# Latent attention: weighted sums from split operands over four gathered query tiles, the next head's first scores ahead of its value projection, low parts reordered

## The chip, the cores and the metric

The kernel is one program on one core of a Trainium2 chip. The metric is the device time of one execution in microseconds. TensorE multiplies matrices into PSUM banks, VectorE and ScalarE work on PSUM and on-chip buffers, GpSimd on on-chip buffers alone, and SyncE issues transfers. Each engine runs its own list of instructions in order; semaphores order the engines against each other.

## The reference

Four layers on one sequence of 1024 positions of width 1024: gated linear attention, dilated windowed attention, differential attention, and multi-head latent attention (MLA). The change touches the last. For each of eight heads, after queries, keys and values have been projected from small normalised latents:

```
sc = (q_nope @ k_nope.T + q_pe @ k_pe.T) * scale        # 1024 x 1024 for each head
p  = softmax(sc, axis=-1)
o  = p @ v                                              # head size 128
...
o = o.reshape(b, s, MLA_WIDTH) * silu(z)
return o @ w_out
```

There is no mask: every query sees all 1024 keys. All is float32. To use the fast product of TensorE, the kernel splits most operands in two, a high part (fp32r, the rounded value) and a low part (the rest), and forms a product as high x high + high x low + low x high: three fp32r products in place of one float32 product.

## The kernel before

`build` runs one phase after another; each phase is a block in which every engine has its own list. Weights pass through the whole program as a stream of 512 KB slots: SyncE loads a slot into `w_raw`, GpSimd splits it into `w_hi` and `w_lo` (`split_slot`, L108 and L110), TensorE uses it and signals `slot_done`. There are two buffers, so the slot of head h+2 is split once the projections of head h are over.

`mla_phase` first computes the rotated parts of all queries (four pairs of heads), then walks through the eight heads. A head has eight tiles of 128 queries. On TensorE, all in PSUM: `at` has two banks of 1024 columns for the scores of even and odd tiles; the same two take the projections of q and k between heads. `pj` has two more: `pj[:,0]` (`v_bank`) takes the value projection, its transpose, and then the transposed probabilities of each tile; `pj[:,1]` (`out`) takes the weighted sums.

The order on TensorE within a head (L2292 to L2310): scores 0, transposes of the values, scores 1, transposes of tile 0's probabilities; then for each tile n the scores of n, the sum of tile n-2 (`output`, L2287) and the transposes of tile n-1 (`turn_p`, L2279); at the end the next head's projections: q before the sum of tile 6, k between the last transposes and the last sum, the value projection after it. Then the next head's scores 0. The scores of a tile are ten fp32r products of 128x512 (L2258 to L2263). The sum of a tile is eight float32 products of 128x128, v against transposed p, which the trace shows as 16 records.

For each tile VectorE takes the row maximum (L2414) and scales it (L2416); ScalarE takes the exponential with its row sum (L2353); VectorE takes the reciprocal (L2408) and multiplies the probabilities by it (L2410); TensorE transposes them; ScalarE copies the bank to `pt` (L2364). At a head's end ScalarE casts the high parts of q and k (L2337, L2341), VectorE subtracts the low parts (L2396, L2400), and multiplies the head's output into the gate `o_t` (L2422). ScalarE copies the projected values (L2343), and their transpose (L2357). Here GpSimd has only the weight split, once a head.

Of the kernel before, what the change touches and what calls it, by code (L numbers as in the profile page):

```python
# [27 lines left out]
P = 128  # L28
# [2142 lines left out]
def mla_phase(nc, g):  # L2171
# [5 lines left out]
    with ExitStack() as ctx:  # L2177
        sb = lambda n, shape, dt=F32: ctx.enter_context(nc.sbuf_tensor("mla_" + n, shape, dt))
        q_hi, q_lo, k_hi, k_lo = (g.x_hi[:, j, :] for j in range(4))
        pe_both = g.x_lo  # L2180
        p, pt = sb("p", [P, 2, S]), sb("p_t", [P, 2, S])
        v, v_t = sb("v", [P, NT, P]), sb("v_t", [P, S])
        swp, q_pe = p, pt
        own = (slice(0, MLA_ROPE), slice(MLA_ROPE, P))
        mx, nm, den, rd = sb("max", [P, 2]), sb("neg_max", [P, 2]), sb("den", [P, 2]), sb("rden", [P, 2])
        names = ("swapped cosined turned pe_ready pe_hi_ready hi_ready lo_ready proj_done vt_done vt_copied v_ready s_done nm_ready exps p_ready "
                 "t_done pt_evac pv_done o_taken").split()
        m = semaphores(nc, "mla_", names)
        block = ctx.enter_context(nc.Block())
        at = g.at  # L2190
# [16 lines left out]
        @block.gpsimd  # L2207
        def _(pool):
            for j in range(PAIRS):
                if j % 2 == 0:  # L2210
                    split_slot(nc, pool, g, s0 + 2 + j // 2, 0)
                pool.wait_ge(m.swapped, j + 1)
                nc.gpsimd.tensor_tensor(swp[:, j % 2, :], swp[:, j % 2, :], g.sin[:, :], ALU.mult).then_inc(m.turned, 1)
            with pool.Fori(0, PAIRS) as i:
                for u in range(2):
                    split_slot(nc, pool, g, s0 + 4 + u, i * 2)

        @block.tensor
        def _(pe):
            def project(bank, u, k_tiles, first_block, signal):  # L2220
                for half in range(2):
                    project_half(nc, g, bank[:, cols[half]], u, half, g.lat_hi, g.lat_lo, k_tiles, first_block, signal=signal if half else None)

            def project_q(u):
                project(q_bank, u, range(N_Q), 0, m.proj_done)

            def project_k(u):
                project(k_bank, u, range(N_Q, N_Q + N_KV), N_Q, m.proj_done)
# [12 lines left out]
            pe.wait_ge(m.swapped, 4)  # L2241
            pe.wait_ge(m.cosined, 4)
            project_k(0)
            project_v(0)

            def head(i, u, last):
                h = i * 2 + u

                def scores(n):
                    if n == 0:  # L2250
                        pe.wait_ge(m.lo_ready, h + 1)
                    elif n >= 2:
                        pe.wait_ge(m.exps, h * NT + (n - 1))
                    tile = slice(n * P, (n + 1) * P)
                    for half in range(2):
                        c = cols[half]
                        dst = at[:, (n % 2) * S:(n % 2 + 1) * S][:, c]
                        nc.tensor.matmul(dst, q_hi[:, tile], k_hi[:, c], start=True, stop=False)  # L2258
                        nc.tensor.matmul(dst, q_hi[:, tile], k_lo[:, c], start=False, stop=False)
                        nc.tensor.matmul(dst, q_lo[:, tile], k_hi[:, c], start=False, stop=False)  # L2260
                        q_rot = pe_both[:, h, tile]
                        nc.tensor.matmul(dst, q_rot, g.k_pe_hi[:, c], start=False, stop=False)
                        mm = nc.tensor.matmul(dst, q_rot, g.k_pe_lo[:, c], start=False, stop=True)  # L2263
                    mm.then_inc(m.s_done, 1)

                def turn_v():
                    pe.wait_ge(m.vt_copied, h + 1)
                    for t in range(NT):
                        mm = nc.tensor.transpose(v_bank[:, t * P:(t + 1) * P], v_t[:, t * P:(t + 1) * P], g.ident[:, :])
                    mm.then_inc(m.vt_done, 1)  # L2270

                def turn_p(n):
                    pe.wait_ge(m.p_ready, h * NT + (n + 1))
                    if n == 0:
                        pe.wait_ge(m.v_ready, h + 1)
                    else:
                        pe.wait_ge(m.pt_evac, h * NT + n)
                    for t in range(NT):
                        mm = nc.tensor.transpose(g.pj[:, 0, t * P:(t + 1) * P], p[:, n % 2, t * P:(t + 1) * P], g.ident[:, :])  # L2279
                    mm.then_inc(m.t_done, 1)  # L2280

                def output(n):
                    pe.wait_ge(m.pt_evac, h * NT + (n + 1))
                    if n == 0:
# [24 lines left out]
                if not last:  # L2309
                    project_v(1 - u)  # L2310

            for h in range(MLA_HEADS):
# [3 lines left out]
        def _(act):  # L2316
# [22 lines left out]
            def take_kv(h):  # L2339
                act.wait_ge(m.proj_done, h * 2 + (2 + 2))  # L2340
                nc.scalar.copy(k_hi, k_bank).then_inc(m.hi_ready, 1)  # L2341
                act.wait_ge(g.slot_done, h + (s0 + 3))
                nc.scalar.copy(v_t[:, :], v_bank).then_inc(m.vt_copied, 1)  # L2343

            def head(i, u, last):
                h = i * 2 + u
                for n in range(NT + 1):
                    if n < NT:
                        b = n % 2
                        if n >= 2:  # L2350
                            act.wait_ge(m.t_done, h * NT + (n - 1))
                        act.wait_ge(m.nm_ready, h * NT + (n + 1))
                        nc.scalar.activation(p[:, b, :], at[:, b * S:(b + 1) * S], ACT.Exp, bias=nm[:, b:b + 1],  # L2353
                                             scale=SCALE, accum_out=den[:, b:b + 1]).then_inc(m.exps, 1)
                        if n == 0:
                            act.wait_ge(m.vt_done, h + 1)
                            nc.scalar.copy(v[:, :, :].rearrange("p t d -> p (t d)"), v_bank).then_inc(m.v_ready, 1)  # L2357
                    elif not last:
                        take_q(h + 1)
                    if n >= 1:  # L2360
                        act.wait_ge(m.t_done, h * NT + n)
                        if n >= 3:
                            act.wait_ge(m.pv_done, h * NT + (n - 2))
                        nc.scalar.copy(pt[:, (n - 1) % 2, :], g.pj[:, 0, :]).then_inc(m.pt_evac, 1)  # L2364
                if not last:
                    take_kv(h + 1)

            take_q(0)
            take_kv(0)
            heads(act, head)  # L2370

        @block.vector
        def _(dve):
# [27 lines left out]

            def head(i, u, last):
                h = i * 2 + u
                for n in range(NT + 1):
                    if n >= 1:
                        b = (n - 1) % 2
                        dve.wait_ge(m.exps, h * NT + n)
                        nc.vector.reciprocal(rd[:, b:b + 1], den[:, b:b + 1])  # L2408
                        dve.drain()
                        nc.vector.tensor_scalar(p[:, b, :], p[:, b, :], rd[:, b:b + 1], None, ALU.mult).then_inc(m.p_ready, 1)  # L2410
                    if n < NT:
                        b = n % 2
                        dve.wait_ge(m.s_done, h * NT + (n + 1))
                        nc.vector.tensor_reduce(mx[:, b:b + 1], at[:, b * S:(b + 1) * S], AX.X, ALU.max)  # L2414
                        dve.drain()
                        nc.vector.tensor_scalar(nm[:, b:b + 1], mx[:, b:b + 1], -SCALE, None, ALU.mult).then_inc(m.nm_ready, 1)  # L2416
                if not last:
# [203 lines left out]
```

## Time and profile before

| | |
|---|---|
| three runs, median (lowest to highest) | 2970.55 us (2966.57 to 2973.16) |
| the profiled execution | 2975.01 us |
| its span in the profile | 2973.2 us, 38764 instructions |
| PE busy | 2798.4 us (94%) |
| PE weight loads | 2301.3 us (77%), beside the products |
| VectorE busy | 1497.5 us (50%) |
| ScalarE busy | 1183.3 us (40%) |
| GpSimd busy | 954.2 us (32%) |

The profile names engines PE (products), PEld (weight loads), DVE (VectorE), ACT (ScalarE), POOL (GpSimd), SP (SyncE). L12 is line 12 of the kernel. Products are pipelined: their starts are one price apart, while a record's duration is longer than that distance. So prices on PE are read from start to start. In the timeline a row is start, duration, engine, line, operation, output from input, count; in brackets how long the engine sat idle before it, and what released it.

### The profile page before, as it was taken

What the parts mean: (1) busy time and instruction counts of PE and PEld (TensorE: products, weight loads), DVE (VectorE), ACT (ScalarE), POOL (GpSimd) and SP (SyncE); (2) the same over time, 40 slices, a digit from 0 to 9 for tenths busy, and PEclk for the clock granted to TensorE, in tenths of its full rate; (3) what the DMA queues carried; (4) which work ended last, traced back from release to release, by engine and by line L of the source; (5) the groups of instructions that cost most, each with busy time, mean ns of one, the idle gap of its engine ahead of it and who ended that gap; (6) DMA issues with size and microseconds to landing.
All of it is one profiled execution on the core that took longest, in us unless ns stands there. A gap on an engine that the chain in (4) does not pass through costs nothing. (4 is left out here: it accounts for less than half of the span.)

```text
span 2973.2 us, 38764 instructions
## 1 busy us (share of the span) xinstructions
PE 2798.4 (94%) x14702; PEld 2301.3 (77%) x14702; DVE 1497.5 (50%) x1956; ACT 1183.3 (40%) x1962; POOL 954.2 (32%) x490
## 2 busy tenths in 40 slices
PE   7999999899999999888799999999799979999988
PEld 6787787688888888776577777777586758888876
DVE  6765665705453244557356656566641334444443
ACT  4123232514444244425345554555522344444331
POOL 4453452164434443330433332323122340000020
PEclk9999999999999999989899999999999989999999
DMA  4224323211100111031211110101131110000021
GB/s 165 84 78 133 121 71 120 72 51 36 36 29 30 43 34 31 22 121 49 67 36 43 36 44 29 44 29 43 43 125 39 42 36 15 8 15 8 15 85 57
DMA packets 57305, 162.33 MB, mean 55 GB/s; under 512 B 8400, under 2 KB 10064, under 8 KB 57168
## 3 DMA queue, kind: packets, MB, share of 16 engines
q1 hardware_dynamic: 49968, 134.17, 13.9%
q10 hardware_dynamic: 7200, 26.22, 2.8%
q8 instruction: 99, 1.62, 0.2%
q14 instruction: 38, 0.31, 0.0%
HBM read 133.99 MB, written 17.99 MB: 51 GB/s over the span
## 5 line engine op out<-in xcount | busy, mean ns | idle before, releaser
L108 POOL TENSOR_SCALAR w_hi<-w_raw 128x1024 fp32r<-128x1024 f32 x126 | 139.5, 1107 | 1446.1 <-PE pj L134 518.6
L110 POOL TENSOR_TENSOR w_lo<-w_raw,w_hi 128x1024 fp32r<-128x1024 f32 x126 | 311.8, 2475 | 19.0 <-issue 5.0
L1300 PE MATMUL pj<-x_hi,w_hi 128*128 128x512 f32 x672 | 278.9, 415 | 4.1 <-POOL w_lo L110 4.0
L1302 PE MATMUL pj<-x_hi,w_lo 128*128 128x512 f32 x672 | 263.3, 392 | 0.0
L1301 PE MATMUL pj<-x_lo,w_hi 128*128 128x512 f32 x672 | 263.0, 391 | 0.0
L132 PE MATMUL pj<-x_hi,w_hi 128*128 128x512 f32 x544 | 219.4, 403 | 7.0 <-DVE o_t L2167 3.7
L1748 PE MATMUL pj<-x_hi,w_hi 128*128 128x512 f32 x480 | 210.9, 439 | 8.5 <-POOL w_lo L110 8.5
L134 PE MATMUL pj<-x_hi,w_lo 128*128 128x512 f32 x544 | 213.4, 392 | 0.0
L133 PE MATMUL pj<-x_lo,w_hi 128*128 128x512 f32 x544 | 213.1, 392 | 0.0
L1993 DVE TENSOR_REDUCE da_neg_max<-at 128x1 f32<-128x1024 f32 x128 | 150.6, 1217 | 84.8 <-PE at L1776 84.5
L1750 PE MATMUL pj<-x_hi,w_lo 128*128 128x512 f32 x480 | 190.4, 397 | 0.0
L1749 PE MATMUL pj<-x_lo,w_hi 128*128 128x512 f32 x480 | 189.7, 395 | 0.0
L824 PE MATMUL pj<-x_hi,out_w_hi 128*128 128x512 f32 x384 | 151.9, 396 | 0.5 <-DVE o_t L984 0.5
L1300 PEld LDWEIGHTS pj<-x_hi,w_hi 128*128 128x128 f32 x672 | 127.6, 190 | 29.8 <-POOL w_lo L110 4.5
L826 PE MATMUL pj<-x_hi,out_w_lo 128*128 128x512 f32 x384 | 150.1, 391 | 0.0
L825 PE MATMUL pj<-x_lo,out_w_hi 128*128 128x512 f32 x384 | 150.0, 391 | 0.0
L1302 PEld LDWEIGHTS pj<-x_hi,w_lo 128*128 128x128 f32 x672 | 126.5, 188 | 27.6
L1301 PEld LDWEIGHTS pj<-x_lo,w_hi 128*128 128x128 f32 x672 | 126.8, 189 | 24.1
L1897 ACT COPY da_p_t<-pj 128x512 f32<-128x512 f32 x128 | 74.9, 585 | 171.5 <-PE pj L1784 167.2
L1794 PEld LDWEIGHTS pj<-da_p_t,da_v 128*128 128x128 f32 x1024 | 127.0, 196 | 14.1 <-ACT da_p_t L1897 9.2
L1534 DVE TENSOR_TENSOR swa_q<-pj,swa_cos 128x512 f32<-128x512 f32 x60 | 41.1, 688 | 191.2 <-PE pj L1302 190.6
L1468 ACT ACTIVATE swa_p<-swa_p,swa_neg_max 128x256 f32<-128x256 f32 (+1 forms) x192 | 89.0, 464 | 120.5 <-DVE swa_neg_max L1569 120.4
(368 smaller groups left out, 6670.9 us busy)
## 6 DMA issues: line engine op xcount, KB each, us to landing
w_raw<-w_slots SPq DMA_DIRECT2D x158, 512.0 KB, 3.5
o_t<-ada_t ACTq DMA_DIRECT2D x24, 512.0 KB, 3.5
ada_row<-ada_t ACTq DMA_DIRECT2D x24, 512.0 KB, 3.5
x_res<-o_t SPq DMA_DIRECT2D x24, 512.0 KB, 2.8
o_t<-x_res SPq DMA_DIRECT2D x24, 512.0 KB, 6.2
da_swapped<-da_raw SPq DMA_DIRECT2D x64, 128.0 KB, 2.3
o_t<-x_t SPq DMA_DIRECT2D x4, 1024.0 KB, 9.1
o_t<-x_t SPq DMA_DIRECT2D x8, 512.0 KB, 5.5
```

The lines of the kernel that those rows point to most:

```text
L110: nc.gpsimd.tensor_tensor(g.w_lo[:, u, :], g.w_raw[:, u, :], g.w_hi[:, u, :], ALU.subtract)\
L132: nc.tensor.matmul(dst, w_hi, x_hi[:, k, cols], start=(j == 0), stop=False)
L133: nc.tensor.matmul(dst, w_hi, x_lo[:, k, cols], start=False, stop=False)
L134: mm = nc.tensor.matmul(dst, w_lo, x_hi[:, k, cols], start=False, stop=(j == n - 1))
L824: nc.tensor.matmul(dst, w_hi[:, w], g.x_hi[:, k, cols[half]], start=(k == 0), stop=False)
L1300: nc.tensor.matmul(proj(half), g.w_hi[:, u, w], g.x_hi[:, k, cols[half]], start=(k == 0), stop=False)
L1301: nc.tensor.matmul(proj(half), g.w_hi[:, u, w], g.x_lo[:, k, cols[half]], start=False, stop=False)
L1302: mm = nc.tensor.matmul(proj(half), g.w_lo[:, u, w], g.x_hi[:, k, cols[half]], start=False, stop=(k == KT - 1))
L1748: nc.tensor.matmul(proj(half), g.w_hi[:, u, w], g.x_hi[:, k, cols[half]], start=(k == 0), stop=False)
L1749: nc.tensor.matmul(proj(half), g.w_hi[:, u, w], g.x_lo[:, k, cols[half]], start=False, stop=False)
L1750: mm = nc.tensor.matmul(proj(half), g.w_lo[:, u, w], g.x_hi[:, k, cols[half]], start=False, stop=(k == KT - 1))
L1993: nc.vector.tensor_reduce(nm[:, col:col + 1], map_banks(c), AX.X, ALU.max, negate=True).then_inc(m.nm_ready, 1)
```

## The change

Four things change in `mla_phase`.

1. The weighted sum takes split operands. Values are held as `v_hi` and `v_lo`, transposed probabilities as `pt_hi` (in free slots of `x_hi`) and `pt_lo`. Four query tiles are gathered side by side, and one `output(half)` per four tiles runs 8 x 3 fp32r products of 128x512 in place of 4 x 8 float32 products of 128x128. ScalarE casts the high part of each tile out of the bank, and VectorE subtracts the low part, from the same bank, before it is free.
2. The normalisation of the probabilities moves from VectorE to GpSimd (`normalize`), with the weight split queued behind that of tile 2. The probabilities' buffers are the two rotation tables, no longer needed.
3. TensorE's order: transposes lag the scores by two tiles; the first gathered sum is between scores 6 and the transposes of tile 4; projections of q and k are cut in halves of 512 columns around the transposes of tiles 6 and 7; the next head's scores 0 come after the second sum, ahead of its value projection.
4. ScalarE copies the projected values after the first exponential (`take_v`). VectorE's low parts follow the next reduction, and the low part of q comes before the last tile's.

```diff
-        p, pt = sb("p", [P, 2, S]), sb("p_t", [P, 2, S])
-        v, v_t = sb("v", [P, NT, P]), sb("v_t", [P, S])
+        v_t, v_hi, v_lo = sb("v_t", [P, S]), sb("v_hi", [P, NT, P], F32R), sb("v_lo", [P, NT, P], F32R)
+        pt_hi, pt_lo = g.x_hi[:, 4:8, :].rearrange("p a (b q) -> p (a b) q", q=HALF), sb("p_t_lo", [P, NT, HALF], F32R)
+        p = (g.cos, g.sin)
...
 # GpSimd
-            with pool.Fori(0, PAIRS) as i:
-                for u in range(2):
-                    split_slot(nc, pool, g, s0 + 4 + u, i * 2)
+            def normalize(h, n):
+                b = n % 2
+                pool.wait_ge(m.rd_ready, h * NT + (n + 1))
+                nc.gpsimd.tensor_scalar(p[b][:, :], p[b][:, :], rd[:, b:b + 1], 0.0, ALU.mult, ALU.add).then_inc(m.p_ready, 1)
+            for h in range(MLA_HEADS):
+                for n in range(NT):
+                    normalize(h, n)
+                    if n == 2:
+                        split_slot(nc, pool, g, s0 + 4 + h % 2, h - h % 2)
...
 # TensorE
+            scores(0, 0)
             project_v(0)
...
-                def output(n):
-                    pe.wait_ge(m.pt_evac, h * NT + (n + 1))
-                    if n == 0:
+                def output(half):
+                    pe.wait_ge(m.pt_evac, h * NT + (4 * half + 4))
+                    if half == 0:
                         pe.wait_ge(m.o_taken, h + 1)
+                    dst = out[:, cols[half]]
                     for t in range(NT):
-                        mm = nc.tensor.matmul(out[:, n * P:(n + 1) * P], v[:, t, :], pt[:, n % 2, t * P:(t + 1) * P],
-                                              start=(t == 0), stop=(t == NT - 1))
+                        nc.tensor.matmul(dst, v_hi[:, t, :], pt_hi[:, t, :], start=(t == 0), stop=False)
+                        nc.tensor.matmul(dst, v_hi[:, t, :], pt_lo[:, t, :], start=False, stop=False)
+                        mm = nc.tensor.matmul(dst, v_lo[:, t, :], pt_hi[:, t, :], start=False, stop=(t == NT - 1))
                     mm.then_inc(m.pv_done, 1)
-                scores(0)
+                scores(h, 1)
                 turn_v()
-                scores(1)
-                turn_p(0)
                 for n in range(2, NT):
-                    scores(n)
-                    output(n - 2)
-                    turn_p(n - 1)
+                    scores(h, n)
+                    if n == 6:
+                        output(0)
+                    turn_p(n - 2)
                 if not last:
...
-                    project_q(1 - u)
-                output(NT - 2)
+                    project_q(1 - u, (0,))
+                turn_p(NT - 2)
+                if not last:
+                    project_q(1 - u, (1,))
+                    pe.wait_ge(m.exps, h * NT + NT)
+                    project_k(1 - u, (0,))
                 turn_p(NT - 1)
                 if not last:
-                    pe.wait_ge(m.exps, h * NT + NT)
-                    project_k(1 - u)
-                output(NT - 1)
+                    project_k(1 - u, (1,))
+                output(1)
                 if not last:
+                    scores(h + 1, 0)
                     project_v(1 - u)
...
 # ScalarE
+                def take_p(n):
+                    act.wait_ge(m.t_done, h * NT + (n + 1))
+                    if n % 4 == 0:
+                        act.wait_ge(m.pv_done, h * 2 + n // 4)
+                    nc.scalar.copy(pt_hi[:, :, (n % 4) * P:(n % 4 + 1) * P], g.pj[:, 0, :].rearrange("p (t q) -> p t q", q=P)).then_inc(m.pt_high, 1)
+                for n in range(NT + 2):
+                    if n >= 2:
+                        take_p(n - 2)
+                    elif n == 1:
+                        act.wait_ge(m.vt_done, h + 1)
+                        nc.scalar.copy(v_hi[:, :, :].rearrange("p t d -> p (t d)"), v_bank).then_inc(m.vh_ready, 1)
                     if n < NT:
...
                         if n == 0:
-                            act.wait_ge(m.vt_done, h + 1)
-                            nc.scalar.copy(v[:, :, :].rearrange("p t d -> p (t d)"), v_bank).then_inc(m.v_ready, 1)
-                    elif not last:
+                            take_v(h)
+                    elif n == NT and not last:
                         take_q(h + 1)
...
                 if not last:
-                    take_kv(h + 1)
+                    take_k(h + 1)
...
 # VectorE
+                def lower_p(n):
+                    dve.wait_ge(m.pt_high, h * NT + (n + 1))
+                    own_cols = slice((n % 4) * P, (n % 4 + 1) * P)
+                    nc.vector.tensor_tensor(pt_lo[:, :, own_cols], g.pj[:, 0, :].rearrange("p (t q) -> p t q", q=P),
+                                            pt_hi[:, :, own_cols], ALU.subtract).then_inc(m.pt_evac, 1)
-                for n in range(NT + 1):
-                    if n >= 1:
+                for n in range(NT + 2):
+                    if 1 <= n <= NT:
                         b = (n - 1) % 2
                         dve.wait_ge(m.exps, h * NT + n)
-                        nc.vector.reciprocal(rd[:, b:b + 1], den[:, b:b + 1])
-                        dve.drain()
-                        nc.vector.tensor_scalar(p[:, b, :], p[:, b, :], rd[:, b:b + 1], None, ALU.mult).then_inc(m.p_ready, 1)
+                        nc.vector.reciprocal(rd[:, b:b + 1], den[:, b:b + 1]).then_inc(m.rd_ready, 1)
                     if n < NT:
...
+                    if n == 1:
+                        dve.wait_ge(m.vh_ready, h + 1)
+                        nc.vector.tensor_tensor(v_lo[:, :, :].rearrange("p t d -> p (t d)"), v_bank,
+                                                v_hi[:, :, :].rearrange("p t d -> p (t d)"), ALU.subtract).then_inc(m.v_ready, 1)
+                    elif n >= 2:
+                        lower_p(n - 2)
+                    if n == NT and not last:
+                        lower_q(h + 1)
                 if not last:
-                    lower_q(h + 1)
                     lower_k(h + 1)
-                dve.wait_ge(m.pv_done, h * NT + NT)
+                dve.wait_ge(m.pv_done, h * 2 + 2)
```

Transposes (`turn_p`), the scores' products and the projections' products are the same as before, in number and shape. `turn_p(n)` still waits until the bank has been read for tile n-1 (`pt_evac`), which is now signalled by the low part.

## Rows read from the trace of the kernel before

**Rows 1.** Windows: PE, PEld, DVE, ACT, POOL busy (instructions), clock, DMA share, GB/s.
```profile
2550.00:2600.00 50.00, 49.26 (x313) 43.55 (x312) 20.80 (x35) 21.42 (x28) 3.42 (x2) 1.00 0.04 11
```

**Rows 2.** Timeline, ScalarE: the value copy of first and last head (start, duration).
```profile
2459.72 1.01 ACT L2357 COPY mla_v<-pj 128x1024 f32<-128x1024 f32 x1
...
2818.54 1.00 ACT L2357 COPY mla_v<-pj 128x1024 f32<-128x1024 f32 x1
```

**Rows 3.** Timeline, PE: one steady query tile of the second head.
```profile
2528.24 0.48 PE L2258 MATMUL at<-x_hi 128*128 128x512 f32 x1
2528.56 0.40 PE L2259 MATMUL at<-x_hi 128*128 128x512 f32 x1
...
2530.61 1.95 PE L2287 MATMUL pj<-mla_p_t,mla_v 128*128 128x128 f32 x16
2532.39 1.04 PE L2279 MATMUL pj<-ident,mla_p 128*128 128x128 f32 x8
2533.18 0.48 PE L2258 MATMUL at<-x_hi 128*128 128x512 f32 x1
```

**Rows 4.** Timeline, PE: the wait before the first probability transposes of a head.
```profile
2511.12 0.40 PE L2263 MATMUL at<-mla_k_pe_lo,x_lo 128*128 128x512 f32 x1
...
2512.14 1.09 PE L2279 MATMUL pj<-ident,mla_p 128*128 128x128 f32 x8 [0.62 <-DVE mla_p L2410]
```

**Rows 5.** Waits between 2500 and 2850 us: in total, times, longest.
```profile
PEld pj L2287 <- ACT mla_p_t L2364: 3.8, 7, 0.5
```

**Rows 6.** Timeline, PE, ScalarE, VectorE: hand-overs between engines at a head's end.
```profile
2496.18 1.01 ACT L2337 CAST x_hi<-at 128x1024 fp32r<-128x1024 f32 x1 [3.08 <-PE at L134]
...
2497.22 1.23 DVE L2396 TENSOR_TENSOR x_hi<-at,x_hi 128x1024 fp32r<-128x1024 f32 x1 [4.08 <-ACT x_hi L2337]
...
2497.76 1.04 PE L2279 MATMUL pj<-ident,mla_p 128*128 128x128 f32 x8
...
2498.84 1.01 ACT L2364 COPY mla_p_t<-pj 128x1024 f32<-128x1024 f32 x1 [1.65 <-PE pj L2279]
...
2511.33 0.75 DVE L2410 TENSOR_SCALAR mla_p<-mla_p,mla_rden 128x1024 f32<-128x1024 f32 x1
```

**Rows 7.** Timeline, VectorE and ScalarE: the softmax of that tile.
```profile
2530.81 1.23 DVE L2414 TENSOR_REDUCE mla_max<-at 128x1 f32<-128x1024 f32 x1 [1.22 <-PE at L2263]
...
2532.30 1.11 ACT L2353 ACTIVATE mla_p<-at,mla_neg_max 128x1024 f32<-128x1024 f32 x1 [2.75 <-DVE mla_neg_max L2416]
...
2533.54 0.16 DVE L2408 RECIPROCAL mla_rden<-mla_den 128x1 f32<-128x1 f32 x1 [1.27 <-ACT mla_p L2353]
```

**Rows 8.** Timeline, PE: from the first value projection to the first tile.
```profile
2446.47 0.39 PE L132 MATMUL pj<-mla_latents_hi,w_hi 128*128 128x512 f32 x1
...
2453.22 0.50 PE L2258 MATMUL at<-x_hi 128*128 128x512 f32 x1 [3.87 <-DVE x_hi L2400]
...
2454.33 0.63 PE L2263 MATMUL at<-mla_k_pe_lo,x_lo 128*128 128x512 f32 x1
...
2456.89 1.37 PE L2269 MATMUL pj<-ident,mla_v_t 128*128 128x128 f32 x8
...
2460.91 1.09 PE L2279 MATMUL pj<-ident,mla_p 128*128 128x128 f32 x8 [0.35 <-DVE mla_p L2410]
```

**Rows 9.** Timeline, PE and VectorE: first transposes and final product, last head.
```profile
2819.72 1.09 PE L2279 MATMUL pj<-ident,mla_p 128*128 128x128 f32 x8 [0.63 <-DVE mla_p L2410]
...
2858.09 1.22 DVE L2422 TENSOR_TENSOR o_t<-o_t,pj 128x1024 f32<-128x1024 f32 x1 [6.06 <-PE pj L2287]
```

**Rows 10.** Timeline, GpSimd and VectorE: side by side in the rotation stage.
```profile
2419.55 1.23 DVE L2387 TENSOR_TENSOR mla_p_t<-pj,rope_cos 128x1024 f32<-128x1024 f32 x1 [12.61 <-ACT mla_p L1637]
...
2419.68 1.05 POOL L108 TENSOR_SCALAR w_hi<-w_raw 128x1024 fp32r<-128x1024 f32 x1 [11.54 <-PE pj L134]
2420.88 2.39 POOL L110 TENSOR_TENSOR w_lo<-w_raw,w_hi 128x1024 fp32r<-128x1024 f32 x1
2423.47 4.74 POOL L2213 TENSOR_TENSOR mla_p<-mla_p,rope_sin 128x1024 f32<-128x1024 f32 x2 [0.20 <-issue]
...
2425.89 3.39 DVE L2390 TENSOR_TENSOR mla_p_t<-mla_p_t,mla_p 128x1024 f32<-128x1024 f32 x1 [5.12 <-POOL mla_p L2213]
```

More of the change, by code:

```diff
@@ L2180, in mla_phase @@
         pe_both = g.x_lo
-        p, pt = sb("p", [P, 2, S]), sb("p_t", [P, 2, S])
-        v, v_t = sb("v", [P, NT, P]), sb("v_t", [P, S])
-        swp, q_pe = p, pt
+        with ExitStack() as front:
+            swp, q_pe = (front.enter_context(nc.sbuf_tensor("mla_front_" + n, [P, 2, S], F32)) for n in ("swapped", "q_pe"))
+        v_t, v_hi, v_lo = sb("v_t", [P, S]), sb("v_hi", [P, NT, P], F32R), sb("v_lo", [P, NT, P], F32R)
+        pt_hi, pt_lo = g.x_hi[:, 4:8, :].rearrange("p a (b q) -> p (a b) q", q=HALF), sb("p_t_lo", [P, NT, HALF], F32R)
+        p = (g.cos, g.sin)
         own = (slice(0, MLA_ROPE), slice(MLA_ROPE, P))
         mx, nm, den, rd = sb("max", [P, 2]), sb("neg_max", [P, 2]), sb("den", [P, 2]), sb("rden", [P, 2])
-        names = ("swapped cosined turned pe_ready pe_hi_ready hi_ready lo_ready proj_done vt_done vt_copied v_ready s_done nm_ready exps p_ready "
-                 "t_done pt_evac pv_done o_taken").split()
+        names = ("swapped cosined turned pe_ready pe_hi_ready hi_ready lo_ready proj_done vt_done vt_copied vh_ready v_ready s_done nm_ready exps rd_ready p_ready "
+                 "t_done pt_high pt_evac pv_done o_taken").split()
         m = semaphores(nc, "mla_", names)
@@ L2213, in _, with project, project_q, project_k @@
                 nc.gpsimd.tensor_tensor(swp[:, j % 2, :], swp[:, j % 2, :], g.sin[:, :], ALU.mult).then_inc(m.turned, 1)
-            with pool.Fori(0, PAIRS) as i:
-                for u in range(2):
-                    split_slot(nc, pool, g, s0 + 4 + u, i * 2)
+            def normalize(h, n):
[7 more added lines that the diff above has]
+                        split_slot(nc, pool, g, s0 + 4 + h % 2, h - h % 2)
         @block.tensor
         def _(pe):
-            def project(bank, u, k_tiles, first_block, signal):
-                for half in range(2):
+            def project(bank, u, k_tiles, first_block, signal, halves=(0, 1)):
+                for half in halves:
                     project_half(nc, g, bank[:, cols[half]], u, half, g.lat_hi, g.lat_lo, k_tiles, first_block, signal=signal if half else None)
[L2224 to L2228, printed above, removed]
+            def project_q(u, halves=(0, 1)):
+                project(q_bank, u, range(N_Q), 0, m.proj_done, halves)
+            def project_k(u, halves=(0, 1)):
+                project(k_bank, u, range(N_Q, N_Q + N_KV), N_Q, m.proj_done, halves)
             def project_v(u):
@@ L2243, in _, with scores @@
             project_k(0)
+            def scores(h, n):
+                if n == 0:
+                    pe.wait_ge(m.lo_ready, h + 1)
+                elif n >= 2:
+                    pe.wait_ge(m.exps, h * NT + (n - 1))
+                tile = slice(n * P, (n + 1) * P)
+                for half in range(2):
+                    c = cols[half]
+                    dst = at[:, (n % 2) * S:(n % 2 + 1) * S][:, c]
+                    nc.tensor.matmul(dst, q_hi[:, tile], k_hi[:, c], start=True, stop=False)
+                    nc.tensor.matmul(dst, q_hi[:, tile], k_lo[:, c], start=False, stop=False)
+                    nc.tensor.matmul(dst, q_lo[:, tile], k_hi[:, c], start=False, stop=False)
+                    q_rot = pe_both[:, h, tile]
+                    nc.tensor.matmul(dst, q_rot, g.k_pe_hi[:, c], start=False, stop=False)
+                    mm = nc.tensor.matmul(dst, q_rot, g.k_pe_lo[:, c], start=False, stop=True)
+                mm.then_inc(m.s_done, 1)
+            scores(0, 0)
             project_v(0)
@@ L2247, in head @@
                 h = i * 2 + u
-                def scores(n):
-                    if n == 0:
[L2251 to L2264, printed above, removed]
                 def turn_v():
@@ L2337, in take_q, with take_k, take_v @@
                 nc.scalar.copy(q_hi, q_bank).then_inc(m.hi_ready, 1)
-            def take_kv(h):
+            def take_k(h):
                 act.wait_ge(m.proj_done, h * 2 + (2 + 2))
                 nc.scalar.copy(k_hi, k_bank).then_inc(m.hi_ready, 1)
+            def take_v(h):
                 act.wait_ge(g.slot_done, h + (s0 + 3))
@@ L2346, in head @@
                 h = i * 2 + u
[L2347 removed]
+                def take_p(n):
[9 more added lines that the diff above has]
+                        nc.scalar.copy(v_hi[:, :, :].rearrange("p t d -> p (t d)"), v_bank).then_inc(m.vh_ready, 1)
                     if n < NT:
                         b = n % 2
[L2350 to L2351 removed]
                         act.wait_ge(m.nm_ready, h * NT + (n + 1))
[L2353 removed]
+                        nc.scalar.activation(p[b][:, :], at[:, b * S:(b + 1) * S], ACT.Exp, bias=nm[:, b:b + 1],
                                              scale=SCALE, accum_out=den[:, b:b + 1]).then_inc(m.exps, 1)
                         if n == 0:
[L2356 to L2358 removed]
+                            take_v(h)
+                    elif n == NT and not last:
                         take_q(h + 1)
[L2360 to L2364 removed]
                 if not last:
[L2366 removed]
+                    take_k(h + 1)
             take_q(0)
[L2369 removed]
+            take_k(0)
             heads(act, head)
```

6 lines of the change are left out of this document (2 added, 4 removed).

## The prediction

> **What bounds the kernel now.** I read the busy shares and the 40 slices of the page first: TensorE is busy 94% of the span, no other engine is past 50%, so a change counts by what it takes from or adds to TensorE's line. The touched stage is the last long one before the output projection, some 400 us. A window inside it [rows 1] shows PE busy 49.26 of 50 us with the clock at 1.00 (the upper level, 2.4 GHz), VectorE 20.80, ScalarE 21.42, GpSimd 3.42. So TensorE also bounds this stage, and three engines have slack. Next the timeline. The value copies of the first and eighth head lie 358.82 us apart [rows 2]: 51.26 us a head. Inside a head, starts on PE [rows 3] give the prices: nine 128x512 products from 2528.56 to 2530.61, 0.228 us each; the weighted sum of one tile (16 records) 1.78 us; eight transposes 0.79 us; and the first product after transposes takes 0.32 us, 0.09 too long. A tile is 2.37 + 1.78 + 0.79 = 4.94 us. The whole head by these: 122 split products (80 scores, 42 projections) 27.8, eight sums 14.2, nine transposes 7.1, about ten restarts of 0.09, together 50.0; the first probability transposes start 1.02 us after the last score product where 0.23 was due [rows 4], 0.8 lost, and the first sum waits 0.5 [rows 5]. That is 51.3, which closes on the 51.26 measured, so this way of adding can be trusted for the new order.
>
> **TensorE's own work.** A head loses eight sums of 1.78 us (14.2) and gains 2 x 24 split products (10.9). Its sum falls to 170 x 0.228 + 7.1 + 0.8 = 46.7 us. If nothing waited, that would be 4.6 us a head and 37 us in all. The question is what now waits.
>
> **The probability bank becomes a ring.** Transposed probabilities go to the one bank pj[:,0]. Before, a copy by ScalarE freed it. Now ScalarE casts the high part, VectorE subtracts the low part out of the same bank, and only then may the next transposes start. Hand-overs [rows 6]: transposes start to copy start 2497.76 to 2498.84, 1.08; a 1.01 us cast start to the subtraction behind it 1.04; a VectorE pass lets PE start 0.06 after its end (2511.33 + 0.75 to 2512.14), so 1.23 + 0.06 = 1.29. The ring is 3.41 us. What PE has to do between two transposes is now only 0.79 + 2.37 = 3.16, since the sum is no longer in each tile. So every ring ends late by 0.25 us or more. Transposes that start after a wait took 1.09 instead of 1.04 [rows 4], which makes the ring 3.46, and a wait ahead of a sum costs its first product about 0.1.
>
> The other engines fit in the ring. The reduction starts 2.57 after the first score product, the exponential 1.49 after it, the reciprocal 1.24 after that [rows 3, 7]. Counted from one tile's transposes: high cast 1.08 to 2.1, exponential 2.0 to 3.2, low part 2.1 to 3.35, reciprocal 3.3, next reduction 3.5 to 4.7, next low part not before 5.5. VectorE is used about 2.95 of 3.41, ScalarE 2.3. I leave these at no cost; if the low part took 0.5 longer VectorE would pass the ring.
>
> **A head in the new order**, from its first probability transposes, with rings of 3.41 (or 3.46) us:
> - four rings until the first gathered sum: 13.64 (13.84); the sum 24 x 0.228 = 5.47 (5.57)
> - two rings, tiles 4 to 6: 6.82 (6.92). Half of the q projection lies in the second and only shortens its wait
> - tile 6 to 7: 0.79 + 0.09 + 15 products (rest of q, half of k) 3.42 = 4.30
> - tile 7 to the second sum: a whole ring, 3.41 (3.46), though PE has only 2.25 of work: 1.2 us idle. Then the sum, 5.47 (5.57)
> - next head's first scores, value projection, second scores: 32 products, 7.29. Ahead of these the low part of k ends at 4.7 after tile 7's transposes, before the sum is over; the gate product of VectorE (1.2) runs under the scores and delays the reduction by nothing. The value copy follows the exponential and is done before its transposes
> - value transposes, high cast, low part, first probability transposes: the same ring, 3.41
>
> Sum 49.8 (50.3). Against 51.26 this gives back 1.46 (0.95) a head, over seven head-to-head steps 10.2 (6.7) us. I take 50.1, between the two, since only some of the restarts are full ones: minus 8.1 us.
>
> **First head.** Before, the first value projection (from 2446.47, twelve products, 2.73 us) ran while PE would have waited for the low part of k: idle 3.87 us until 2453.22 [rows 8]. Now it stands behind the scores. From 2456.89, when these had been issued, it takes 2.73 + 2.28 + 3.41 to the first probability transposes: 2465.3 instead of 2460.91, plus 4.4. PE also now rests 6.6 us before it starts. In the trace the products fell to 0.43 us apart (1.2 GHz) only from 2454.33, 1.1 us after the 3.87 us rest; if all ten score products are issued at the lower level, it is 0.6 more. I take plus 4.7, ends 4.4 and 5.1.
>
> **Last head.** Before, 38.37 us from the first transposes to the gate product [rows 9]. Now eight rings, two sums and 0.2: 38.4 (39.0), since without projections nothing fills the rings. Plus 0.4, ends 0 and 0.6. The gain per head is absent here.
>
> **GpSimd.** It gets the normalisation, 64 passes of 128x1024 with a scale read from memory, which no row shows. Bounds: 1.05 us, its pass with a constant, and 2.4, its pass over two tensors [rows 10]. I take 1.1, the pass with one tensor read. Chain: reciprocal at 3.5, normalised by 4.7, used at 6.9; no cost at either end. Only once a head the weight split (1.05 + 2.39 and drains, 3.65) is queued between tiles 2 and 3. From tile 0's transposes: normalise 3.55 to 4.65, split to 8.3, tile 3 to 9.5, wanted at 10.2. Hidden by 0.7 us; this cover is thin. Weights are split some 10 us later than before and wanted a head later.
>
> Do GpSimd and VectorE slow each other? The rows show both cases: a VectorE product with both inputs in the buffer took 3.39 us beside GpSimd (2425.89), one with an input in the PSUM bank took 1.23 beside a running GpSimd pass (2419.55) [rows 10]. Every large VectorE pass of the new head reads a bank, so 1.23 stands.
> The Trainium skill, "SBUF — State Buffer", section "Who interferes with whom", says that a VectorE instruction with at most one SBUF input, outside the two-port modes, does not contend; by that rule the sum is the same, and if it were wrong here at 3.39 us, each ring would grow by 2.2 us.
>
> The gathered high and low parts are written with gaps between rows, which no row of this stage shows; bounds 0 and 0.1 a pass, by the spread of 1.00 to 1.11 us among ScalarE's passes of this size [rows 2, 7]. I take 0, the nearest (cast at 1.01).
>
> **Sum.** -8.1 + 4.7 + 0.4 = -3.0 us. The profiled execution was 2975.0 us (span 2973.2), so 2972.0; it lies 4.5 above the median, which gives 2967.5. Ends from the terms alone: -5.8 and -1.0. What a measurement can tell from no change is 0.2%, 5.9 us.
>
> **Rivals.**
> 1. Shorter rings, faster. If the hand-overs overlap more than the rows let me see (3.25 a ring), the seven rings of a head, the value ring and eight in the last give 0.16 x 64 = 10 us more: 2957. For it: the 1.08 holds the tail of the last transposes, and ends of products are only modelled in a profile. Against: each of the three pieces is measured under an actual wait. It passes 0.2% below a ring of 3.38. Chance 0.28 for all of that side.
> 2. GpSimd's queue, slower. The normalisation of tile 3 stands behind the split. It decides once a pass is over 1.5 us; at 2.4 tile 3 is ready at 12.1 instead of 10.2, 1.8 a head, 14 us: 2982. For: no row with a scale from memory. Against: passes with one tensor read took 1.05. Chance 0.10.
> 3. The clock, slower. TensorE now rests shortly in every tile, 1.2 us a head, and in the last head 2.6 us per ring. If each head pays one tile's ten scores at 0.43 instead of 0.228, plus 2.0 a head, 16 us: 2984. Against: heads with a wait of 0.8 kept 1.00 [rows 1, 4], and a 3.87 us rest was the one that cost. Chance 0.05.
> The Trainium skill speaks for it: "TensorE: Matmul & The Clock Gate", section "A second HAM failure mode: psum-queue depth-cycling", reports that small rests between groups of products made the clock swing; the trace shows no such swing at this stage's present rests.
> 4. Slow gapped passes: 0.1 on both passes makes 64 x 0.2 = 13 us, 2980. Chance 0.07.
>
> The forecast has 0.50: faster 0.28, same 0.50, slower 0.22. The range, 2959 to 2980, reaches into rival 1 and to rival 4.
>
> **What would show it.** Right: a period of 50.1 between value copies; transposes of probabilities 3.4 to 3.5 apart, with PE waiting about 0.3 on VectorE's low part in each, and 1.2 before the second sum; first probability transposes 4.7 later than before; PE's busy time down by some 25 us while the span hardly moves. Wrong: PE waiting for GpSimd's normalisation, a granted clock under 1.00 between heads, or a ring away from 3.45 by more than 0.1.

## The result and the profile after

The changed kernel is slower, by 0.3%: median 2979.44 us (2976.01 to 2981.82, seven runs) against 2971.88 (2966.57 to 2974.59, seven runs) for the kernel before, ratio 1.0029, 95% interval 1.0019 to 1.0039. The forecast was 2967.5, no change that can be told.

The busy line and one window of the changed kernel (columns as in [rows 1]):

```profile
PE 2779.5 (93%) x14062; PEld 2253.2 (76%) x14062; DVE 1530.2 (51%) x1964; ACT 1181.6 (40%) x1962; POOL 1025.1 (34%) x554
```

```profile
2550.00:2600.00 50.00, 47.64 (x240) 38.05 (x239) 26.02 (x36) 20.25 (x29) 12.38 (x10) 1.00 0.04 11
```

TensorE's busy time fell by 18.9 us and the span rose by 3.8. In the window it works 47.64 of 50 us where it worked 49.26 [rows 1]: work went, and waits came. To see where, I measured one stage in every trace, from VectorE's first product of the queries' rotation (L2387 before, in [rows 10]; L2414 after) to the gate product of the eighth head. Its start in the changed kernel:

```profile
2419.53 1.23 DVE L2414 TENSOR_TENSOR mla_front_q_pe<-pj,rope_cos 128x1024 f32<-128x1024 f32 x1 [12.74 <-ACT mla_front_swapped L1637]
```

Before it takes 438.54 us, after it 444.39: plus 5.85. The rest of the difference lies in stages whose code is the same: in these two traces what comes behind the stage is 2.0 us shorter after the change (113.1 for 115.1), while the medians lie 7.6 apart. Why is not shown. So I judge by this stage as well as by the times.

The timeline of the changed kernel gives the three parts of the 5.85. First the copies of the projected values of the first and last head, then TensorE and VectorE at the first head and at the last:

```profile
2460.62 1.01 ACT L2364 COPY mla_v_t<-pj 128x1024 f32<-128x1024 f32 x1
...
2816.12 1.02 ACT L2364 COPY mla_v_t<-pj 128x1024 f32<-128x1024 f32 x1
...
2453.20 0.79 PE L2265 MATMUL at<-x_hi 128*128 128x512 f32 x1 [6.56 <-DVE x_hi L2427]
...
2457.20 0.62 PE L2270 MATMUL at<-mla_k_pe_lo,x_lo 128*128 128x512 f32 x1
2457.63 0.42 PE L132 MATMUL pj<-mla_latents_hi,w_hi 128*128 128x512 f32 x1
...
2466.19 1.06 PE L2292 MATMUL pj<-ident,rope_cos 128*128 128x128 f32 x8 [0.17 <-DVE mla_v_lo L2451]
...
2821.68 1.06 PE L2292 MATMUL pj<-ident,rope_cos 128*128 128x128 f32 x8 [0.16 <-DVE mla_v_lo L2451]
...
2863.92 1.22 DVE L2461 TENSOR_TENSOR o_t<-o_t,pj 128x1024 f32<-128x1024 f32 x1 [7.85 <-PE pj L2304]
```

- Seven heads, from first probability transposes to first probability transposes: 2821.68 - 2466.19 = 355.5 us, 50.8 a head (the value copies agree: 355.50 / 7), against 51.26 [rows 2]: minus 3.3. Forecast minus 8.1.
- First head: transposes at 2466.19 instead of 2460.91 [rows 8]: plus 5.3. Forecast plus 4.7.
- Last head: 42.24 us to the gate product instead of 38.37 [rows 9]: plus 3.9. Forecast plus 0.4.

The forecast called the way round the one bank a ring: transposes, cast, subtraction, and then the next transposes into the same bank. It shows in one tile, across three engines (PEld is TensorE's weight load):

```profile
2469.78 1.06 PE L2292 MATMUL pj<-ident,rope_sin 128*128 128x128 f32 x8 [0.23 <-DVE mla_p_t_lo L2435]
...
2470.88 1.01 ACT L2375 CAST x_hi<-pj 128x1024 fp32r<-128x1024 f32 x1 [1.40 <-PE pj L2292]
...
2471.93 1.23 DVE L2435 TENSOR_TENSOR mla_p_t_lo<-pj,x_hi 128x1024 fp32r<-128x1024 f32 x1 [0.86 <-ACT x_hi L2375]
...
2473.27 0.86 PEld L2292 LDWEIGHTS pj<-ident,rope_cos 128*128 128x128 f32 x8 [0.55 <-issue]
...
2473.30 1.07 PE L2292 MATMUL pj<-ident,rope_cos 128*128 128x128 f32 x8 [0.15 <-DVE mla_p_t_lo L2435]
```

Transposes to cast 1.10, cast to subtraction 1.05, subtraction to the next transposes 1.37: a ring of 3.52. The subtraction ends at 2473.16; the weights load 0.11 later. The bracket before that load says "issue": the profile shows no signal that TensorE waited for in that time. Before the change the transposes behind a VectorE pass started 0.06 after its end [rows 4, 6].

The last head, its two last rings and the windows around them (window columns as above, the clock is the third last):

```profile
2848.30 1.07 PE L2292 MATMUL pj<-ident,rope_cos 128*128 128x128 f32 x8 [2.45 <-DVE mla_p_t_lo L2435]
2851.82 1.94 PE L2292 MATMUL pj<-ident,rope_sin 128*128 128x128 f32 x8 [2.45 <-DVE mla_p_t_lo L2435]
2856.12 0.79 PE L2302 MATMUL pj<-x_hi,mla_v_hi 128*128 128x512 f32 x1 [2.36 <-DVE mla_p_t_lo L2435]
```

```profile
2845.00:2850.00 5.00, 1.92 (x16) 1.47 (x14) 2.32 (x4) 2.71 (x4) 2.04 (x2) 1.00 0.01 3
2850.00:2855.00 5.00, 1.94 (x8) 1.57 (x8) 1.38 (x2) 1.43 (x2) 0.00 (x0) 0.52 0.00 0
2855.00:2860.00 5.00, 3.88 (x9) 3.11 (x10) 1.07 (x1) 0.00 (x0) 0.00 (x0) 0.50 0.00 0
```

After two rests of 2.45 us, with 1.07 us of transposes between them, the clock is at 0.50, its lower level of 1.2 GHz. The last transposes take 1.94 instead of 1.07, and the second sum's first product 0.79.

### The profile page after: what moved, and what is told of

It reads as the page before. It is cut to its first block and busy times, and to the rows that moved or that the text cites. A ratio compares the mean times of both kernels' runs of the same rounds, so it can differ in the third digit from the quotient of the medians.

```text
span 2977.0 us, 37436 instructions
## 1 busy us (share of the span) xinstructions
PE 2779.5 (93%) x14062; PEld 2253.2 (76%) x14062; DVE 1530.2 (51%) x1964; ACT 1181.6 (40%) x1962; POOL 1025.1 (34%) x554
## 5 line engine op out<-in xcount | busy, mean ns | idle before, releaser
L2435 DVE TENSOR_TENSOR mla_p_t_lo<-pj,x_hi 128x1024 fp32r<-128x1024 f32 x64 | 78.4, 1225 | 112.1 <-ACT x_hi L2375 112.1
```

## The experiments

The table has the stage of each, from one trace, and the ratio to the kernel before on the same chip. The median of the kernel before was 2973.11 us beside e1 to e4 and 2970.03 beside e5 to e8, so medians of the two groups are compared by their ratios.

| kernel | stage, us | median, us | ratio (95% interval) |
|---|---|---|---|
| before | 438.5 | 2971.88 | |
| changed | 444.4 | 2979.44 | 1.0029 (1.0019 to 1.0039) |
| e1 waits exchanged | 441.0 | 2975.48 | 1.0008 (0.9999 to 1.0017) |
| e2 no low part | 413.8 | 2947.15 | 0.9905 (0.9890 to 0.9921) |
| e3 bank in halves | 413.7 | 2950.59 | 0.9920 (0.9906 to 0.9933) |
| e4 value first | 441.0 | 2976.38 | 1.0011 (1.0002 to 1.0020) |
| e5 last head filled | 441.4 | 2976.09 | 1.0023 (1.0011 to 1.0034) |
| e6 e3 + e4 + e1 | 410.2 | 2943.34 | 0.9916 (0.9902 to 0.9931) |
| e7 e6 + values in halves | 408.0 | 2943.71 | 0.9911 (0.9898 to 0.9923) |
| e8 normalise on VectorE | 446.9 | 2981.74 | 1.0050 (1.0030 to 1.0070) |

**e1, the order of two waits.**

```diff
                 def turn_p(n):
-                    pe.wait_ge(m.p_ready, h * NT + (n + 1))
                     if n == 0:
                         pe.wait_ge(m.v_ready, h + 1)
                     else:
                         pe.wait_ge(m.pt_evac, h * NT + n)
+                    pe.wait_ge(m.p_ready, h * NT + (n + 1))
```

> The changed kernel with the two waits ahead of each tile's transposes exchanged: first the one for the bank, then the one for the normalised probabilities. Theory A: in the changed kernel the low part lets the transposes start 0.14 us after its end, where the first transposes of a head before the change started 0.06 after theirs, because the signal that comes last is waited for in second place. Exchanged, a ring of 3.52 becomes 3.44; about 47 of them wait on the low part, so 3.8 us less, 2975.6. Theory B: the 0.14 belongs to these transposes whatever the order: ring 3.52, 2979.4.

Two starts of tile transposes in its second head:

```profile
2526.29 1.09 PE L2292 MATMUL pj<-ident,rope_cos 128*128 128x128 f32 x8
2529.75 1.09 PE L2292 MATMUL pj<-ident,rope_sin 128*128 128x128 f32 x8
```

The ring is 3.46, a head 50.4, the stage 3.4 us shorter; the interval of its ratio lies below that of the changed kernel. Theory A holds: the hand-over from VectorE falls from 0.14 to 0.06 us when the wait whose signal comes last stands first. The eight transposes then take 1.09 us instead of 1.06, so the ring gains 0.06 and not the 0.08 expected. By which mechanism TensorE's list loses it was not looked into.

**e2, without the low part of the probabilities** (the output lacks that part, and counts the product of the high parts twice).

```diff
-                    nc.scalar.copy(pt_hi[...], ...).then_inc(m.pt_high, 1)
+                    nc.scalar.copy(pt_hi[...], ...).then_inc(m.pt_evac, 1)
...
-                        nc.tensor.matmul(dst, v_hi[:, t, :], pt_lo[:, t, :], start=False, stop=False)
+                        nc.tensor.matmul(dst, v_hi[:, t, :], pt_hi[:, t, :], start=False, stop=False)
...
-                    elif n >= 2:
-                        lower_p(n - 2)
```

> The changed kernel without the low part of the probabilities (left out of the computation): VectorE's subtraction is gone, ScalarE's cast frees the bank, and the second of the three products of a sum takes the high part again, so that TensorE's work is the same. Theory A, the ring of transposes, cast and subtraction sets the pace of a tile: it falls to 2.2 us, TensorE's own 3.16 takes its place, a head takes 47.0 instead of 50.8, the last head 5 less, in all some 33 us less: 2946. Theory B, TensorE's own work or the exponential's chain bounds the tile: no change within 3 us, 2979.

```profile
2563.43 1.04 PE L2292 MATMUL pj<-ident,rope_sin 128*128 128x128 f32 x8
2566.59 1.04 PE L2292 MATMUL pj<-ident,rope_cos 128*128 128x128 f32 x8
```

3.16 from tile to tile with TensorE's work unchanged, 47.2 a head, the stage 30.6 shorter. The subtraction set the pace. The edit takes away VectorE's work as well as its place in the ring; e3, which keeps the work, tells the two apart.

The last head of e2 shows something else. Its last three waits:

```profile
2819.96 1.06 PE L2292 MATMUL pj<-ident,rope_cos 128*128 128x128 f32 x8 [1.20 <-ACT x_hi L2375]
2822.39 1.93 PE L2292 MATMUL pj<-ident,rope_sin 128*128 128x128 f32 x8 [1.36 <-POOL rope_sin L2221]
2825.42 0.79 PE L2302 MATMUL pj<-x_hi,mla_v_hi 128*128 128x512 f32 x1 [1.10 <-ACT x_hi L2375]
```

With rests of 1.20 and 1.36 us the clock falls here too: it is 0.53 from 2822 to 2829 us, and the transposes take 1.93.

**e3, the bank in two halves.** Transposes, cast and subtraction signal after 512 columns each.

```diff
-                    for t in range(NT):
-                        mm = nc.tensor.transpose(...)
-                    mm.then_inc(m.t_done, 1)
+                    for k in range(2):
+                        if n:
+                            pe.wait_ge(m.pt_evac, h * 2 * NT + (2 * n - 1 + k))
+                        for t in range(4 * k, 4 * k + 4):
+                            mm = nc.tensor.transpose(...)
+                        mm.then_inc(m.t_done, 1)
...
+                    for k in range(2):
+                        act.wait_ge(m.t_done, h * (2 * NT) + (2 * n + 1 + k))
...
+                        nc.scalar.copy(pt_hi[:, 4 * k:4 * k + 4, ...], g.pj[:, 0, cols[k]]...).then_inc(m.pt_high, 1)
...
+                    for k in range(2):
+                        dve.wait_ge(m.pt_high, h * (2 * NT) + (2 * n + 1 + k))
+                        nc.vector.tensor_tensor(pt_lo[:, 4 * k:4 * k + 4, own_cols], ..., ALU.subtract).then_inc(m.pt_evac, 1)
```

> The changed kernel with transposes, cast and subtraction of a tile signalled in two halves of 512 columns, so that the next tile's first four transposes may start when the first half has been read. All work is kept. Theory A, the ring bounds: a half's ring is about 2.4 us, the tile takes TensorE's 3.16, a head 47.6 instead of 50.8, the second sum waits 0.5 instead of 1.0: some 25 us less, 2954. Theory B: the halves cost VectorE 1.38 instead of 1.23 and ScalarE 1.17 instead of 1.01 a tile, VectorE has then 3.2 us of work a tile and becomes the bound at 3.3: 12 less, 2967.

One tile, on TensorE, ScalarE and VectorE:

```profile
2566.62 1.03 PE L2293 MATMUL pj<-ident,rope_sin 128*128 128x128 f32 x8
2569.79 1.04 PE L2293 MATMUL pj<-ident,rope_cos 128*128 128x128 f32 x8
...
2567.25 1.07 ACT L2377 CAST x_hi<-pj 128x512 fp32r<-128x512 f32 x2 [0.94 <-PE pj L2293]
...
2568.23 1.29 DVE L2439 TENSOR_TENSOR mla_p_t_lo<-pj,x_hi 128x512 fp32r<-128x512 f32 x2
2569.55 0.16 DVE L2446 RECIPROCAL mla_rden<-mla_den 128x1 f32<-128x1 f32 x1
2569.99 1.23 DVE L2450 TENSOR_REDUCE mla_max<-at 128x1 f32<-128x1024 f32 x1 [0.28 <-PE at L2270]
```

Theory A, and more: 3.17 a tile, 47.5 a head, the stage 30.7 shorter with all work kept. The two half passes take 1.07 and 1.29 us together, hardly more than the whole ones, and VectorE still waits 0.28 for the scores, so B falls. VectorE has all its work and the tile still takes 3.17, so it was the ring that held it. What exceeds the forecast is mostly the last head: its rings are shorter and its clock stays up, and it takes 34.3 us from its first probability transposes to the gate product instead of 42.2. Its last waits:

```profile
2824.88 1.16 PE L2293 MATMUL pj<-ident,rope_cos 128*128 128x128 f32 x8 [1.36 <-DVE mla_p_t_lo L2439]
2827.00 1.16 PE L2293 MATMUL pj<-ident,rope_sin 128*128 128x128 f32 x8 [0.96 <-DVE mla_p_t_lo L2439]
2829.62 0.50 PE L2303 MATMUL pj<-x_hi,mla_v_hi 128*128 128x512 f32 x1 [1.46 <-DVE mla_p_t_lo L2439]
```

The rests are about as long as in e2, where the clock fell; here it is 1.00 from 2824 to 2831 us. What separates the two was not looked into. So the stages of e2 and e3 are equal by chance: a head of e2 is 0.3 us shorter, its last head 2.5 us longer.

**e4, value projection before the next head's first scores.**

```diff
-            scores(0, 0)
             project_v(0)
+            scores(0, 0)
...
                 if not last:
-                    scores(h + 1, 0)
                     project_v(1 - u)
+                    scores(h + 1, 0)
...
                 if not last:
                     take_k(h + 1)
+                    take_v(h + 1)
```

> The changed kernel with the value projection ahead of the next head's first scores again, for all heads, and ScalarE's copy of the projected values ahead of the first exponential. Theory A: the first scores gain nothing from going first, since the value's own ring (transposes, cast, subtraction) sets the first probability transposes either way: heads stay at 50.8. Only the first head changes: its value projection hides in the wait for the low part of k again, the clock falls later, first probability transposes 3.5 earlier: 2976. Theory B: going first hides the chain maximum, exponential, reciprocal and normalisation behind the value projection, and without it each head loses those 2.7 us: 19 more and 3.5 less, 2995.

TensorE's first scores and the first head's first probability transposes (a few records of this one are missing):

```profile
2454.74 0.51 PE L2265 MATMUL at<-x_hi 128*128 128x512 f32 x1 [2.83 <-DVE x_hi L2427]
...
2464.52 0.74 PE L2292 MATMUL pj<-ident,rope_cos 128*128 128x128 f32 x5 [0.16 <-DVE mla_v_lo L2451]
```

9.8 us between the two instead of 13.0; before the change it was 7.7 [rows 8]. So 3.2 of the first head's 5.3 are the place of the value projection; in the other 2.1 the transposes wait for the values' own low part (`mla_v_lo` in the bracket), a share that no run tests by itself. The gate products of e4 lie 50.8 us apart, as without the edit, and the stage is 3.4 shorter. So this part of the change gives nothing in a head and costs its place in the first one.

**e5, the last head's rests filled** with 27 products.

```diff
+                def fill(bank, exps, count):
+                    pe.wait_ge(m.exps, h * NT + exps)
+                    for _ in range(count):
+                        nc.tensor.matmul(bank[:, cols[0]], q_hi[:, 0:P], k_hi[:, cols[0]], start=True, stop=True)
+                if last:
+                    fill(q_bank, NT - 1, 9)
                 turn_p(NT - 2)
+                if last:
+                    fill(k_bank, NT, 9)
...
                 turn_p(NT - 1)
+                if last:
+                    fill(k_bank, NT, 9)
```

> The changed kernel with 27 extra products of 128x512 in the last head only, nine ahead of the transposes of tile 6, nine ahead of those of tile 7 and nine ahead of the second sum, into score banks that are no longer read; the output is the same. Theory A: the last head ends late because TensorE's rests of 2.45 us a ring let its clock fall to 1.2 GHz, which stretches the last transposes and the second sum. The extra products fit in the rests (9 x 0.228 = 2.05), the clock stays, the last ring is 3.5 instead of 4.3 and the sum 5.6 instead of 7.6: gate product 2.9 earlier, 2976.5. Theory B: the last head is long by its eight rings alone: the extra products gain nothing, 2979.4 or a little more.

```profile
2852.86 1.06 PE L2292 MATMUL pj<-ident,rope_sin 128*128 128x128 f32 x8 [0.38 <-DVE mla_p_t_lo L2446]
2856.29 0.50 PE L2302 MATMUL pj<-x_hi,mla_v_hi 128*128 128x512 f32 x1 [0.27 <-DVE mla_p_t_lo L2446]
...
2862.11 1.22 DVE L2472 TENSOR_TENSOR o_t<-o_t,pj 128x1024 f32<-128x1024 f32 x1 [5.87 <-PE pj L2304]
```

```profile
2850.00:2855.00 5.00, 4.62 (x27) 3.70 (x26) 1.22 (x1) 2.03 (x2) 0.49 (x1) 1.00 0.01 3
2855.00:2860.00 5.00, 4.73 (x21) 3.55 (x20) 1.23 (x1) 0.00 (x0) 0.00 (x0) 1.00 0.00 0
```

More work ends sooner: the clock stays at 1.00, and from the last transposes to the gate product it takes 9.25 us instead of 12.10. From its first transposes the last head takes 39.35 instead of 42.24, the stage is 3.0 shorter, as theory A says. The time of the whole does not tell this apart by itself; the intervals of the changed kernel and of this one overlap.

**e6 and e7, put together.** e6 joins e3, e4 and e1. e7 handles the values' transposes, cast and subtraction in halves too (`v_ready`, `vh_ready` and `vt_done` counted twice a head).

> Three edits together, all work kept: the bank in halves (2950.6 by itself), the value projection first (3.1 less by itself) and the exchanged waits, which now matter only for tile 0 of each head (0.08 x 8). Theory A, the gains are of different waits and add up: 2946.8. Theory B: with the ring gone, the first head's delay or the chain of the first exponential is covered or uncovered by something else, and the value projection's place costs what it gave: 2950.6.

> The kernel with half banks, value first and exchanged waits, and the values' own ring in halves of 512 columns too. Theory A: the last wait of a head before its sums, 0.2 to 0.3 us ahead of tile 0's transposes, goes: 2.2 us less, 2944.6. Theory B: the extra pass of VectorE delays tile 2's maximum and so the exponential, and TensorE waits for that instead: 2946.8 or more.

Of e7, a window, and value transposes, tile 0 and tile 1:

```profile
2550.00:2600.00 50.00, 49.83 (x260) 41.60 (x259) 28.64 (x49) 24.07 (x41) 12.89 (x11) 1.00 0.03 11
```

```profile
2504.13 1.04 PE L2282 MATMUL pj<-ident,mla_v_t 128*128 128x128 f32 x8
2507.32 1.03 PE L2295 MATMUL pj<-ident,rope_cos 128*128 128x128 f32 x8
2510.49 1.04 PE L2295 MATMUL pj<-ident,rope_sin 128*128 128x128 f32 x8
```

The gains add: stages of 410.2 and 408.0, heads of 47.5 and 47.25. In the middle heads TensorE is busy 49.83 of 50 us, so they are bound by its own work again. Both beat the kernel before, by 0.8 to 0.9%, and so the changed one, which is slower than it. Between e6 and e7 only the traces show a difference; by the times e6 and e7 can't be told from e3 either.

**e8, the normalisation back on VectorE.** GpSimd no longer calls `normalize`.

```diff
-                        nc.vector.reciprocal(...).then_inc(m.rd_ready, 1)
+                        nc.vector.reciprocal(...)
+                        dve.drain()
+                        nc.vector.tensor_scalar(p[b][:, :], p[b][:, :], rd[:, b:b + 1], None, ALU.mult).then_inc(m.p_ready, 1)
```

> The changed kernel with the normalisation back on VectorE (drain and 0.75 us pass behind the reciprocal), GpSimd left with the weight split. Theory A: VectorE has 0.5 us to spare in a ring of 3.52; 0.8 us more makes the next low part start 0.25 late in each ring, some 12 us in all: 2991. Theory B: the slack and the overlap of passes are enough, and one hand-over through GpSimd less helps: 2979.

```profile
2522.81 0.16 DVE L2441 RECIPROCAL mla_rden<-mla_den 128x1 f32<-128x1 f32 x1
2523.05 0.75 DVE L2443 TENSOR_SCALAR rope_cos<-rope_cos,mla_rden 128x1024 f32<-128x1024 f32 x1
2523.71 1.22 DVE L2447 TENSOR_REDUCE mla_max<-at 128x1 f32<-128x1024 f32 x1
2525.01 0.15 DVE L2449 TENSOR_SCALAR mla_neg_max<-mla_max 128x1 f32<-128x1 f32 x1
2525.08 1.21 DVE L2434 TENSOR_TENSOR mla_p_t_lo<-pj,x_hi 128x1024 fp32r<-128x1024 f32 x1
2526.43 0.16 DVE L2441 RECIPROCAL mla_rden<-mla_den 128x1 f32<-128x1 f32 x1
```

Theory A's size was wrong, and the result is nearer to B: VectorE needs 3.62 us from reciprocal to reciprocal, 0.1 over the ring, and only in a few rings of a head; a head takes 50.95, the stage is 2.5 longer, not 12. Of the 2.5, 1.3 lie in the last head, where the clock falls one ring sooner. By the times the two kernels can't be told apart. With the bank handled whole, what GpSimd takes over is worth little. With the ring gone and 3.16 a tile it should be worth more, which was not run.

## Why the prediction was wrong

Between the forecast of -3.0 us in the stage and the measured +5.9 lie 8.8 us: 4.8 in the seven heads, 3.5 in the last head, 0.6 in the first.

- **TensorE's work** was right: 46.7 us a head was forecast, and e7, nearly free of waits, takes 47.25.
- **The ring** was the right mechanism, and its places too: each tile, 1 us before the second sum, the values' own ring. The term that failed is the hand-over "a VectorE pass lets PE start 0.06 after its end": 0.14 here, with the wait in second place. The ring is 3.52, not 3.41 to 3.46. By e1 this is 0.38 us a head, 2.7 in all. And "I take 50.1, between the two" was a wrong choice, for the other 2.1: with that hand-over shortened (e1), a head takes 50.4, at the end worked out for rings with a full restart (its terms add up to 50.4; the prediction has 50.3). Transposes behind every wait are restarts, so nothing spoke for the middle. Together the seven heads gave back 3.3 us instead of 8.1.
- **The first head** failed in size only, 5.3 for 4.7: all ten score products ran at the lower level, as the upper end (5.1) had it, and the longer hand-over in the values' own ring is half of what is left.
- **The last head** is the step that failed outright: "Plus 0.4, ends 0 and 0.6" became 3.9. It left the clock at nothing in this term, though rests of 2.6 us a ring there were written down, and gave it a chance of 0.05 with heads in the middle in mind, where it indeed stayed at 1.00. Of the 3.9, the clock is 2.9 (e5: 39.35 us instead of 42.24); 0.4 was forecast, and the other 0.6 is mostly the longer ring.
- **GpSimd** held: the scale from memory takes 1.12 us, TensorE's products never wait for a pass.
- **The rivals.** 1 fell (a ring of 3.52, not 3.25), and so did 2 and 4; 3 was right in kind, at another place, and for 3 us instead of 16. In the changed kernel rests of 0.25 us a tile and 1.0 us a head left the clock at 1.00, and rests of 2.45 us with 1.1 us of work between them brought the lower level. Between these the runs draw no line: rests of 1.20 and 1.36 us brought it in e2, 1.36 and 0.96 did not in e3. The Trainium skill, "TensorE: Matmul & The Clock Gate", section "A second HAM failure mode: psum-queue depth-cycling", reports that short rests of TensorE between groups of products made its clock swing. The traces agree for the last head, and not for the middle ones.
- **The signs.** None of the three signs of being wrong came: no wait of TensorE for GpSimd, no fallen clock between heads, a ring within 0.1 of 3.45. They looked at the middle heads alone, and a miss of 0.07 us a ring passed them.
- Net: -3.3 + 5.3 + 3.9 = +5.9 in the stage, against -3.0.

## What to carry to other kernels

When work is taken from the engine that bounds a stage, write out the ring around each single buffer, with every hand-over in it: here 3.52 us of ring stood against 3.16 us of work, and though 26 us of products were freed (3.3 us in each of eight heads), the stage became 5.9 us longer. Here signalling the buffer in halves was worth the most by far of the edits that keep all work: it cost 0.1 us a tile and gave back 30 us. Work through the first and the last round of a loop by themselves: there the neighbours' work that fills the waits is missing, and here TensorE's clock fell in the gaps.

## What the runs showed of the hardware

The order of two waits ahead of one instruction of TensorE was worth 0.06 us a ring, 3.4 us in all (e1): here it was better to wait first for the signal that comes last. Splitting a pass of 1024 columns in two cost ScalarE 0.06 (1.01 to 1.07) and VectorE 0.06 (1.23 to 1.29): in e3 a half pass takes 0.59 and 0.68 us by itself, and two that follow each other overlap by about 0.1. Writing with gaps cost nothing: cast 1.01, subtraction 1.23.
